# Hybrid decoder trunk on eight cores: order of the first tiles, roots for the next layer, ones beside V, and result stores by tile

## The edit

Four edits, in `front`, `ple`, `pool` and `sp`.

1. Layer 0's start. `scaled` of the first three pairs follows the root of its own pair at once; from the fourth pair on it follows the squares of the next pair, as before (pair 3 is scaled behind the squares of pair 4). SP issues h[4] and h[5] ahead of its wait for the value weights.
2. Boundary of the layers. Ln and Exp of tiles 0 to 11 are made by ScalarE at t = 13 of layer 0's embedding (`roots_next(l, 0, 12)`), between the sigmoids of tile 13 and those of tile 14. The squares of tiles 14 and 15 move out of `ple` into layer 1's `front`, ahead of scaled(2) and scaled(3), and Ln and Exp of tiles 12 to 15 follow scaled(3). TensorE's transposes use the banks 6, 7, 4, 5 in place of 4, 5, 6, 7, and its wait for the embedding's last product goes from turn(0) to turn(2), the first that takes bank 4.
3. Ones. In layer 1 they are set by GpSimd, behind its issue of the second half of `pT` and ahead of its wait for `v_h`, and counted by `o_one`, for which SP's stores and GpSimd's `qgz` memsets wait. In layer 0 VectorE sets them as before.
4. Result. Sixteen stores of one tile in place of four of four.

```diff
+    FB = (6, 7, 4, 5)
...
-    def n_root(l):
+    def n_root(l, t):
-        return 8 + l
+        return t // 2 + 1 if l == 0 else 6 + 2 * l + (1 if t < 12 else 2)
...
                 elif t == 0 and l > 0:
+                    nc.tensor.wait_ge(a_hT, l * 16)
+                elif t == 2 and l > 0:
                     nc.tensor.wait_ge(v_sgm, l * 32)
-                    nc.tensor.wait_ge(a_hT, l * 16)
-                pt = bank_bf(4 + t % 4)
+                pt = bank_bf(FB[t % 4])
...
             if l > 0:
-                nc.scalar.wait_ge(a_nss, l * 32 + 16)
-                act_(out=sq[:, :], in_=ss[:, :], func=AF.Ln, scale=1.0 / D, bias=epsc[:, 0:1]).then_inc(a_fln, 1)
-                nc.scalar.wait_ge(a_fln, n_root(l))
-                act_(out=rstd[:, :], in_=sq[:, :], func=AF.Exp, scale=-0.5).then_inc(a_frs, 1)
-                for t in range(16):
+                for t in range(4):
+                    if t >= 2:
+                        squares_next(l - 1, 12 + t)
+                    scaled(t)
+                roots_next(l - 1, 12, 16)
+                for t in range(4, 16):
                     scaled(t)
                 return
             for t in range(0, 16, 2):
                 squares(t)
                 squares(t + 1)
-                if t > 0:
+                if t > 6:
                     scaled(t - 2)
                     scaled(t - 1)
                 root(t)
+                if t < 6:
+                    scaled(t)
+                    scaled(t + 1)
             scaled(14)
             scaled(15)
+        def roots_next(l, t0, t1):
+            nc.scalar.wait_ge(a_nss, (l + 1) * 32 + t1)
+            nc.scalar.wait_ge(v_est, l * 32 + 32)
+            act_(out=sq[:, t0:t1], in_=ss[:, t0:t1], func=AF.Ln, scale=1.0 / D, bias=epsc[:, 0:1]).then_inc(a_fln, 1)
+            nc.scalar.wait_ge(a_fln, n_root(l + 1, t0))
+            act_(out=rstd[:, t0:t1], in_=sq[:, t0:t1], func=AF.Exp, scale=-0.5).then_inc(a_frs, 1)
...
                 if t >= 2 and l + 1 < n_layers:
-                    squares(t - 2)
-            if l + 1 < n_layers:
-                squares(14)
-                squares(15)
+                    squares_next(l, t - 2)
+                if t == 13 and l + 1 < n_layers:
+                    roots_next(l, 0, 12)
...
             if l > 0:
                 nc.vector.wait_ge(p_proj, l * 32)
                 nc.vector.wait_ge(v_ple, l * 32)
-            v.memset(Vst[:, :, :].rearrange("p t (i o e) -> p (t i) o e", o=3, e=64)[:, :, 1, :], 1.0).then_inc(v_one, 1)
+            else:
+                v.memset(Vst[:, :, :].rearrange("p t (i o e) -> p (t i) o e", o=3, e=64)[:, :, 1, :], 1.0).then_inc(v_one, 1)
...
             dma(out=pT1[:, :, :], in_=pv[:, :, 1024:2048]).then_inc(d_pT, 16)
             if l + 1 < n_layers:
+                nc.gpsimd.memset(Vst[:, :, :].rearrange("p t (i o e) -> p (t i) o e", o=3, e=64)[:, :, 1, :], 1.0).then_inc(o_one, 1)
                 nc.gpsimd.wait_ge(v_h, l * 32 + 32)
...
-            if t == 4:
+            if t == 6:
                 nc.sync.wait_ge(d_wV, 16)
             dma(out=h[:, t, :], in_=xv[:, t, :]).then_inc(d_h[t], 16)
...
-        for g in range(4):
-            nc.sync.wait_ge(v_ple, (n_layers - 1) * 32 + 8 * g + 8)
-            dma(out=ov[:, 4 * g:4 * g + 4, :], in_=h[:, 4 * g:4 * g + 4, :]).then_inc(d_out, 16)
-        nc.sync.wait_ge(d_out, 64)
+        for t in range(16):
+            nc.sync.wait_ge(v_ple, (n_layers - 1) * 32 + 2 * t + 2)
+            dma(out=ov[:, t, :], in_=h[:, t, :]).then_inc(d_out, 16)
+        nc.sync.wait_ge(d_out, 256)
```

More of the change, by code:

```diff
@@ L294, in build @@
                                                              S("v_orn"), S("v_gmix"))
-    o_zero = S("o_zero")
+    o_zero, o_one = S("o_zero"), S("o_one")
     v_k0 = S("v_k0")
@@ L836, in scaled @@
             def scaled(t):
-                nc.scalar.wait_ge(a_frs, t // 2 + 1 if l == 0 else n_root(l))
+                nc.scalar.wait_ge(a_frs, n_root(l, t))
                 if t >= 4:
@@ L857, in front, with squares_next @@
                 root(t)
+                if t < 6:
+                    scaled(t)
+                    scaled(t + 1)
             scaled(14)
             scaled(15)
+        def squares_next(l, t):
+            nc.scalar.wait_ge(v_ple, (l * 16 + t + 1) * 2)
+            if t == 0:
+                nc.scalar.wait_ge(a_ess, l * 16 + 16)
+                nc.scalar.wait_ge(a_ers, l * 12 + 12)
+                nc.scalar.wait_ge(a_eln, l * 12 + 12)
+            else:
+                nc.scalar.wait_ge(a_nss, (l + 1) * 32 + t)
+            act_(out=junk[:, :], in_=h[:, t, :], func=AF.Square, accum_out=ss[:, t:t + 1]).then_inc(a_nss, 1)
+        def roots_next(l, t0, t1):
[4 more added lines that the diff above has]
+            act_(out=rstd[:, t0:t1], in_=sq[:, t0:t1], func=AF.Exp, scale=-0.5).then_inc(a_frs, 1)
         def gla(l):
@@ L1126, in ple @@
         def ple(l):
[L1127 to L1136, removed]
             for t in range(16):
@@ L1182, in turned @@
                 nc.vector.wait_ge(p_tr, n_tr(l, t))
-                v.tensor_tensor(out=xnT[:, :, t * 128:(t + 1) * 128], in0=bank_bf(4 + t % 4),
+                v.tensor_tensor(out=xnT[:, :, t * 128:(t + 1) * 128], in0=bank_bf(FB[t % 4]),
                                 in1=gcols[:, l, 0, :].unsqueeze(2).to_broadcast([128, 8, 128]), op=ALU.mult).then_inc(v_xT, 1)
@@ L1468, in pool @@
             if l > 0:
+                nc.gpsimd.wait_ge(o_one, l)
                 nc.gpsimd.wait_ge(v_est, l * 32)
@@ L1537, in sp @@
         for l in range(n_layers):
-            nc.sync.wait_ge(v_one, l + 1)
-            if l > 0:
+            if l == 0:
+                nc.sync.wait_ge(v_one, 1)
+            else:
+                nc.sync.wait_ge(o_one, l)
                 nc.sync.wait_ge(p_unit, l * 32)
```

## The computation

```python
for i in range(DEPTH):
    xn = rmsnorm(h, pre_mix_g[i])
    proj = xn @ w_in[i]
    ...
    mix = jnp.concatenate([o_gla, o_dil], axis=-1).astype(h.dtype) @ w_out[i]
    h = h + rmsnorm(mix, post_mix_g[i])
    xn = rmsnorm(h, pre_mlp_g[i])
    f = jnp.square(jax.nn.relu(xn @ w_mlp_in[i])) @ w_mlp_out[i]
    h = h + rmsnorm(f, post_mlp_g[i])
    h = h + jax.nn.sigmoid(h @ w_ple_gate[i]) * (p[i] @ w_ple_proj[i])
return h
```

## The kernel as it stood

| | |
|---|---|
| median of 3 timed runs | 1947.66 us (1947.13 to 1951.09) |
| profiled run | 1946.75 us |
| span of its slowest core (3) | 1945.7 us; the eight cores 1941.8 to 1945.7 |
| granted TensorE clock, mean of a core | 0.990 to 0.992 |
| busy in that span | PE 1825.3 us, ACT 950.8, DVE 842.5, POOL 99.0 |
| DMA | 165.32 MB, mean 85 GB/s |

### Profiler output for the unedited kernel

One profiled execution on the slowest core, in us unless ns is written; L12 is line 12 of the kernel. 1 busy time (PEld: TensorE's weight loads), 2 busy tenths in 40 slices (PEclk: granted clock), 3 DMA queues, 4 the chain that ended last, 5 costly groups with the idle time before them and its releaser, 6 DMA issues.

```text
span 1945.7 us, 32057 instructions; the slowest of 8 cores (1941.8 to 1945.7 us)
## 1 busy us (share of the span) xinstructions
PE 1825.3 (94%) x11728; PEld 885.4 (46%) x11728; DVE 842.5 (43%) x1102; ACT 950.8 (49%) x1538; POOL 99.0 (5%) x109
## 2 busy tenths in 40 slices
PE   4999999898999999999989999998899999999998
PEld 2444455443444444444544444554444444444443
DVE  4557644274340055205574584434734301550074
ACT  6457666785320144116854586677933002440174
POOL 2000000000000000010020000000000000000000
PEclk9999999899999999999999999999999999999999
DMA  9703322732545464664353023257044455556523
GB/s 226 129 1 45 99 50 66 147 110 39 81 66 86 66 87 66 101 96 77 139 126 66 4 42 99 56 106 210 11 62 69 72 81 74 79 77 108 91 62 130
DMA packets 155927, 165.32 MB, mean 85 GB/s; under 512 B 55008, under 2 KB 141184, under 8 KB 155520
## 3 DMA queue, kind: packets, MB, share of 16 engines
q0 software_dynamic: 89584, 93.97, 32.9%
q1 hardware_dynamic: 66192, 69.30, 11.4%
HBM read 234.15 MB, written 23.07 MB: 132 GB/s over the span
## 4 chain that ended last, share of the span: by engine, by line
PE 74%; ACT 9%; issue 9%; DVE 5%; DMA 1%; ACTq 0%; DVEq 0%; POOL 0%; SPq 0%; POOLq 0%
PE pp L336 39%; PE pp L746 22%; PE pp L573 3%; PE pp L639 2%; ACT junk L1028 2%; ACT rs L994 1%; ACT ebf L984 1%; PE pp L689 1%; PE pp L598 1%; ACT rs L996 1%; PE pp L535 1%; DMA wbV<-w_in 1%; PE pp L611 1%; DVE mixT L1349 1%; PE pp L646 1%
## 5 line engine op out<-in xcount | busy, mean ns | idle before, releaser
L1407 DVE SCALAR_TENSOR_TENSOR hidT<-pp,sqr 128x512 bf16<-128x512 f32 x256 | 175.3, 690 | 423.3 <-ACT sqr L1064 423.3
L1064 ACT ACTIVATE sqr<-pp 128x512 f32<-128x512 f32 x256 | 152.6, 597 | 260.9 <-PE pp L336 232.6
L336 PE MATMUL pp<-x2T,wbA 128*128 128x512 bf16 x1024 | 227.9, 383 | 16.3 <-DVE hidT L1407 15.2
L1081 ACT COPY fbuf<-pp 128x512 f32<-128x512 f32 x64 | 37.3, 582 | 388.2 <-PE pp L746 388.2
L746 PE MATMUL pp<-wbA,hidT 128*128 128x512 bf16 x1024 | 224.9, 379 | 0.0
L746 PE MATMUL pp<-wbB,hidT 128*128 128x512 bf16 x1024 | 224.3, 379 | 0.0
L336 PE MATMUL pp<-x2T,wbB 128*128 128x512 bf16 x1024 | 223.6, 379 | 0.0
L336 PEld LDWEIGHTS pp<-x2T,wbA 128*128 128x128 bf16 x1024 | 100.8, 99 | 140.8 <-issue 23.0
L336 PEld LDWEIGHTS pp<-x2T,wbB 128*128 128x128 bf16 x1024 | 100.2, 98 | 120.8
L746 PEld LDWEIGHTS pp<-wbB,hidT 128*128 128x128 bf16 x1024 | 100.1, 98 | 119.8
L746 PEld LDWEIGHTS pp<-wbA,hidT 128*128 128x128 bf16 x1024 | 99.7, 98 | 118.5
(11 more groups left out here) (152 smaller groups left out, 2346.9 us busy)
## 6 DMA issues: line engine op xcount, KB each, us to landing
h<-x SPq DMA_DIRECT2D x32, 512.0 KB, 12.2
wbA<-w_mlp_in POOLq DMA_DIRECT2D x16, 1024.0 KB, 9.5
wbB<-w_mlp_in POOLq DMA_DIRECT2D x16, 1024.0 KB, 9.6
wbA<-w_mlp_out POOLq DMA_DIRECT2D x16, 1024.0 KB, 9.4
wbB<-w_mlp_out POOLq DMA_DIRECT2D x16, 1024.0 KB, 9.2
Vn<-v_natural SPq DMA_DIRECT2D x16, 768.0 KB, 5.9
h_between<-h SPq DMA_DIRECT2D x16, 512.0 KB, 2.8
h<-h_between SPq DMA_DIRECT2D x16, 512.0 KB, 13.7
```

The lines of the kernel that those rows point to most:

```text
L336: ins = nc.tensor.matmul(ps, lhsT=lhs_list[i], rhs=rhs_list[i], start=(i == 0), stop=(i == n - 1))
L1064: act_(out=sqr[:, q % 2, :], in_=bank(HB[q % 4]), func=AF.Square).then_inc(a_hsq, 1)
L1407: v.scalar_tensor_tensor(out=hidT[:, fb * 4 + q // 2, (q % 2) * 512:(q % 2 + 1) * 512], in0=bank(HB[q % 4]), scalar=0.0, in1=sqr[:, q % 2, ...
```

## Timing with the edit

The kernel needs nearly the same time, 0.41% less.

| | before | after |
|---|---|---|
| median of 10 runs each on one chip | 1948.40 us | 1940.64 us |
| ratio | | 0.9959, 95% interval 0.9948 to 0.9969 |
| profiled run | 1946.75 us | 1941.02 us |
| spans of the eight cores | 1941.8 to 1945.7 us | 1934.0 to 1939.9 us |

The change is 0.41% faster. The forecast was 1937.9 us (0.50%); the time lies 2.7 us above it and inside the range. The sign was right; the boundary gave less than its term, and one sentence of the prediction, "Nothing between them changes", was false. Some runs of most kernels are 20 us or more longer with part of the chip at a lower clock: the medians of this table count them, the ratios and the times given for the experiments leave them out, and the last two groups of experiments, in which most runs of the kernel before were such, have no ratio.

What follows compares the result with a forecast made beforehand. The prediction took TensorE, on the chain for 74% of the span, to bound the kernel. Gains of 2.8 (start), 3.2 (boundary) and 3.8 us (end) sum to 9.8, taking 1947.66 to 1937.9 us; range 1935.0 to 1943.0.

Steps and rivals of the forecast that it cites:

- Nothing between them changes: Stages between start, layer boundary and end keep their length, as each waits only for the one in front; 0 us.
- Start, -2.8: Layer 0's start: ScalarE's train of squares and scalings runs earlier, so TensorE does too; gain 2.8 us, bounds 1.5 to 4.
- Boundary, -3.2: Between the layers: values(2) of layer 1 starts 3.7 us earlier at full clock, 3.2 us after the clock's share.
- and of these 1.3 us the wait for xsF[4] swallows 0.8: Layer boundary: half clock costs values(0) 1.3 us more, of which 0.8 hides behind the wait for xsF[4].
- 0.2 to 0.4 us later: End of layer 0's embedding: TensorE finishes 0.2 to 0.4 us later because the sigmoids of tile 14 are delayed.
- Rival A: Layer boundary gives nothing, through 1.2 GHz up to turn(4) or dearer table switches; total gain 6.3 us, 1941.4 us, chance 15%.
- End, -3.8: Output store: the last one carries 512 KB, not 2048, and lands in 2.8 us, not 6.6; gain 3.8 us.
- Rival D: End: the small store lands as slowly as the large one; gain 6.5 us at most, time 1941.4 us, chance 3%.
- C: Start gives nothing, as h[6] and later tiles come as late as ScalarE could use them before; 1940.7 us, chance 8%.
- Ones: 0: Layer 1's ones set by GpSimd: no gain of its own, and cost taken as 0 of a possible 3.5 us.
- rival B: GpSimd's memset holds VectorE up for 3.5 us in the residual chain; gain 6.3 us, time 1941.4 us, chance 5%.

Runs made afterwards that it cites:

- warm_boundary: The changed kernel with 13 matmuls into unused banks at layer 1's start, only to keep TensorE busy between its transposes; 1937.50 us, ratio 0.9956.
- boundary_only: The kernel before with only the layer-boundary edit and the ones set by GpSimd, without the new start and the sixteen stores; 1948.09 us, ratio 0.9994.
- shift4: The changed kernel with four idle matmuls more at the head of layer 1's `gla`; layer 1 takes 914.4 us against 914.5, no total time given.
- shift8: The changed kernel with eight idle matmuls more at the head of layer 1's `gla`; layer 1 takes 914.7 us against 914.5, no total time given.

## Review

### Why the prediction was right and wrong

- **Start, -2.8: -2.74 in the mean**, but by a sum of two misses. The weights landed 1 us and the tiles h[6] to h[8] 2 to 3 us earlier than I worked out on core 3, and that core gained 4.8 us. The other cores of before had been earlier than it (front ends of 64.1 to 67.4 us), and in after the last tile waited for is late on some: square 9 starts from 30.0 to 35.4 us. I took the slowest core's trace for all. Its gain was the largest there was, as it happened to be late in that run. That the mean came out at my 2.8 is luck.
- **Boundary, -3.2: -1.92** (-2.79 and +0.87). The mechanism holds at each row: 3.2 us of delay for the sigmoid, three table loads in front of xsF[4], turn(0) behind square 13. Two sizes were off. The step "and of these 1.3 us the wait for xsF[4] swallows 0.8" failed: the clock stayed at half until 985, through turn(2), values(0) and turn(3), and the wait for xsF[4] never came last. `warm_boundary` puts the clock's whole price at 2.0 us, where I had 0.5. And "0.2 to 0.4 us later" for the embedding's end was 0.87, of which 0.70 is one wait for the product of tile 14.
- **Rival A** (clock to turn(4), nothing gained) was half true: that far the clock did stay down, but values(0) came so early that 1.9 us are left. Its other half fell: each of the table loads takes 1.28 us, and Ln, Exp and the next load follow with gaps of less than 0.1 us. The Trainium skill (ScalarE: Activation LUTs, What ACT_TABLE_LOAD costs) puts a drain of about 1.38 us beside each load. It is not in these rows: with it the 3.2 us would be 6.
- **"Nothing between them changes, as each stage waits only for the one in front": failed**, +1.64 us on every core. The reason given is true of semaphores and false of the clock. Whether TensorE's clock falls in the wait of 1.62 us in the fourth pair depends on where the wait comes, and the boundary edit moved it. `boundary_only` shows it, `shift4` and `shift8` take it away again with 0.9 and 1.8 us of idle work, and the distance from the clock's return at the boundary sorts all 80 cores of the table above. That is the largest part of the 2.5 us between the sum of -9.8 and the measured -7.3: +1.3 boundary, +1.6 layer 1, +0.1 each at the start and ahead of layer 0's embedding, -0.6 end.
- **End, -3.8: -4.4**, the upper bound. The tail was 7.14 us in the mean of the cores, not the 6.6 of the issue's median, and the small store lands in 2.6 us and not 2.8. Rival D falls with it, and C with the start. (D's own sum is loose: without the end's 3.8 us the gain is 6.0 and the time 1941.7, not 1941.4.)
- **Ones: 0, right** as far as it was tested. Beside GpSimd's memset VectorE was not held up (rival B), and left on VectorE the memset would have cost 3.2 us. The Trainium skill (GPSIMD Engine Reference, Specifications) has GpSimd share its SBUF interfaces with VectorE and lets VectorE instructions with two SBUF inputs, as these are, contend. The trace shows no contention with this memset: 1.28 and 1.23 us, as in before.

### What to carry to other kernels

Work out each term on all cores and not on the slowest alone: the one that sets the time before needn't set it after. When an edit shortens a gap of TensorE, price the work behind the gap at half clock until the trace shows otherwise, and ask whether a few idle matmuls can stand in the wait; they pay where they fill waits (13 at the boundary: 2.0 us; 6 in a wait of 1.62: no cost) and lose where they stand in a busy stretch (24 in the fourth pair: 2.6 us there, and 3 more in later falls). And an edit of a few microseconds can lengthen a stage far behind it by 1 to 3 us through the clock alone, so edits worth less than that are judged by their own stretch, on all cores, and not by the total.

### What was not expected of the hardware

- A clock fall 320 us behind an edit that leaves the work around it the same, on eight cores of eight, and gone again with a shift of 0.9 us. It costs 1.3 us. It comes where the wait ends at most 314.3 us behind the clock's return at the boundary and not from 314.7 on; why there stays open.
- GB/s say little about the room on the DMA engines: 166 with the value weights alone and 261 with h beside them, at nearly the same share of busy time (1.14 and 1.10). A byte of the weights, converted from f32 to bf16 on the way, takes more than twice the time of a byte of h.
- A store of 512 KB as the last act of a program lands in 2.6 us from its issue, the same as `h_between`'s in mid-program, though the spans of the eight cores differ by no more than 6 us.
